# Encoder block on 8 cores: q and k of the dilated attention kept in token order, their scaling on two engines, and other waits at the FFN's start

### What is the reference?

```python
# x (32, 2048, 1024); dilated groups (window, dilation): (128,1), (512,4), (2048,16); 8 heads of 64
h = rms_norm(x, norm1_g)
proj = h @ w_in                      # dilated q/k/v, retention, memory queries, 3 gates
# dilated attention, per group g with dilation r:
q = rms_norm(p[:, :, g, 0], q_norm_g[g]);  k = rms_norm(p[:, :, g, 1], k_norm_g[g])
# positions fall into r residue classes (t -> t.reshape(b, s // r, r, h, dh)); in a class a band of +-64
scores = q k^T * 64**-0.5 - slope * distance;  o, lse = softmax(scores) v
o = sum over g of softmax_g(lse) * o_g
merged = gates[0]*(y_dil @ w_bd) + gates[1]*(y_ret @ w_br) + gates[2]*(y_mem @ w_bm)
x = x + merged @ w_out
h2 = rms_norm(x, norm2_g)
u, gate = split(h2 @ w_ffn_in)       # width 2816 each
x = x + (gelu(depthwise_conv3(u)) * gate) @ w_ffn_out
```

### What does the change do?

q and k are stored in token order, by one multiplication with plain slices, and each block now writes only its own key instead of all four; the score matmuls read keys (weights) and queries (moving) with the stride r. The scaling of q and k, and the eviction of the first group's accumulators, may be taken by ScalarE or VectorE. The modelled duration of the accumulator's additions grows by 0.4 us. In the FFN, the second row of up blocks (j = 1) and the first row of gate blocks (j = 0) wait for the end of all 16 output-projection tasks' matmuls (`Omm`); before, the former waited for the first row of up blocks and the latter for nothing but its inputs.

```diff
-def TT(out, in0, in1, op, rd, wr, fast=False):
+def TT(out, in0, in1, op, rd, wr, fast=False, more=0.0):
     return Op("vector", [lambda e: e.tensor_tensor(out=out, in0=in0, in1=in1, op=op)], rd, wr,
-              0.157 + _n(out) / (1920.0 if fast else 960.0), 0.06)
+              0.157 + more + _n(out) / (1920.0 if fast else 960.0), 0.06)
...
-                dv_ = dst.rearrange("p (c i) -> p c i", c=r)
...
-                yield Op("vector", [lambda e: e.tensor_scalar(out=qf.ap, in0=bk.ap[:], scalar1=pcol(gcol), scalar2=None, op0=ALU.mult)],
-                         bk.keys + ["par"], qf.keys, 0.69, 0.06)
+                yield (Op("vector", [lambda e: e.tensor_scalar(out=qf.ap, in0=bk.ap[:], scalar1=pcol(gcol), scalar2=None, op0=ALU.mult)],
+                          bk.keys + ["par"], qf.keys, 0.69, 0.06),
+                       ACT(qf.ap, bk.ap[:], AF.Copy, bk.keys + ["par"], qf.keys, scale=pcol(gcol)))
...
-                i0, ni = (512 * tt) // r, 512 // r
-                yield GTT(dv_[:, :, i0:i0 + ni], qf.ap.rearrange("p (i c) -> p c i", c=r), rb.ap.rearrange("p (i c) -> p c i", c=r), ALU.mult,
-                          qf.keys + rb.keys, dk_)
+                yield GTT(dst[:, 512 * tt:512 * tt + 512], qf.ap, rb.ap, ALU.mult, qf.keys + rb.keys, dk_[tt:tt + 1])
...
-                            cs = slice((cl + k4) * 128, (cl + k4 + 1) * 128)
+                            cs = slice(cl + k4, cl + k4 + r * 127 + 1, r)
...
-                        q0 = cl * nsub + 128 * m - 64
+                        q0 = 128 * m - 64
...
-                            fns.append(f_mm(bs[hh].ap[:, ii * 256 + x0:ii * 256 + x1], dk[hp, cl * nsub + 128 * m:cl * nsub + 128 * (m + 1)],
-                                            dq[hp, q0 + x0:q0 + x1], True, True))
+                            fns.append(f_mm(bs[hh].ap[:, ii * 256 + x0:ii * 256 + x1], dk[hp, cl + r * 128 * m:cl + r * (128 * m + 127) + 1:r],
+                                            dq[hp, cl + r * (q0 + x0):cl + r * (q0 + x1 - 1) + 1:r], True, True))
...
-                            yield VCOPY(avs[hh], views[hh], bn[hh].keys, acck[hh])
+                            yield EVICT(avs[hh], views[hh], bn[hh].keys, acck[hh])
...
-                            yield TT(avs[hh], avs[hh], views[hh], ALU.add, bn[hh].keys + acck[hh], acck[hh])
+                            yield TT(avs[hh], avs[hh], views[hh], ALU.add, bn[hh].keys + acck[hh], acck[hh], more=0.4)
...
+                yield CNT(16, "Omm", b)
...
             def f_u(j, tt):
...
-                if j > 0:
+                if j == 1:
+                    yield WAIT("Omm", b)
+                if j > 1:
                     yield WAIT("u", b, j - 1)
...
             def f_g(j, tt):
...
-                if j > 0:
+                if j == 0:
+                    yield WAIT("Omm", b)
+                else:
                     yield WAIT("u", b, j)
```

### Where does the old version spend its time?

One profiled execution on the slowest core, in us unless ns is written; L12 is line 12 of the kernel. 1 busy time (PEld: TensorE's weight loads), 2 busy tenths in 40 slices (PEclk: granted clock), 3 DMA queues, 4 the chain that ended last, 5 costly groups with the idle time before them and its releaser, 6 DMA issues.

```text
span 5506.9 us, 92875 instructions; the slowest of 8 cores (5492.7 to 5506.9 us)
## 1 busy us (share of the span) xinstructions
PE 5232.7 (95%) x33264; PEld 2716.6 (49%) x33264; DVE 3263.9 (59%) x4171; ACT 2553.2 (46%) x4313; POOL 639.5 (12%) x630
## 2 busy tenths in 40 slices
PE   7999999999998899999999889999999989999999
PEld 4555444444555444444455544444445654444444
DVE  4777645663388764566337875466534786546651
ACT  6768523332476852332247685233225668423320
POOL 1211110000111120000011212000001121100000
PEclk9999999999999999999999999999999999999999
DMA  7322446325522152622652215262265221436223
GB/s 142 36 26 21 58 42 142 43 37 172 87 21 28 18 67 33 148 39 37 176 81 24 26 16 67 33 153 39 32 183 73 24 26 17 65 41 146 39 43 115
DMA packets 535777, 360.10 MB, mean 65 GB/s; under 512 B 326816, under 2 KB 476832, under 8 KB 535328
## 3 DMA queue, kind: packets, MB, share of 16 engines
q0 software_dynamic: 458544, 175.27, 28.4%
q1 hardware_dynamic: 76784, 178.88, 9.9%
HBM read 460.13 MB, written 68.16 MB: 96 GB/s over the span
## 4 chain that ended last, share of the span: by engine, by line
PE 80%; DVE 7%; ACT 5%; issue 5%; DMA 2%; POOL 0%; DVEq 0%; SPq 0%; ACTq 0%; POOLq 0%
PE ps L432 79%; ACT arena L450 5%; DVE arena L458 4%; PE ps L436 1%; DVE arena L468 1%; DVE arena L1057 1%; DMA arena<-x 1%; DVE arena L481 1%; DMA arena<-w_in 1%; DMA arena<-mem 0%; ACT arena L454 0%; DMA out<-arena 0%; DVE arena L475 0%; ACT L450 0%; DMA arena<-out 0%
## 5 line engine op out<-in xcount | busy, mean ns | idle before, releaser
L432 PE MATMUL ps<-hT,arena 128*128 128x512 bf16 x13312 | 3088.6, 381 | 54.4 <-ACT arena L454 14.4
L432 PEld LDWEIGHTS ps<-hT,arena 128*128 128x128 bf16 x13312 | 1281.3, 98 | 1533.4 <-issue 118.0
L432 PE MATMUL ps<-arena 128*128 128x512 bf16 (+8 forms) x10784 | 1749.8, 314 | 114.6 <-DVE arena L458 49.3
L458 DVE TENSOR_TENSOR arena<-arena,ps 128x512 f32<-128x512 f32 (+1 forms) x1248 | 918.1, 767 | 1055.8 <-PE ps L432 835.1
L450 ACT ACTIVATE arena<-ps 128x512 bf16<-128x512 f32 (+4 forms) x1488 | 971.5, 676 | 1018.8 <-PE ps L432 999.6
L450 ACT ACTIVATE arena<-arena 128x512 f32<-128x512 f32 (+4 forms) x1008 | 791.2, 799 | 1039.2 <-DVE arena L468 559.8
L432 PEld LDWEIGHTS ps<-arena 128*128 128x128 bf16 (+2 forms) x10784 | 814.1, 98 | 922.8 <-issue 235.1
L458 DVE TENSOR_TENSOR arena<-arena 128x512 bf16<-128x512 f32 (+4 forms) x1082 | 868.6, 815 | 281.6 <-ACT arena L450 234.2
L432 PE MATMUL ps<-arena,hT 128*128 128x128 bf16 (+1 forms) x7168 | 595.3, 230 | 8.9 <-DVE arena L1057 3.4
L432 PEld LDWEIGHTS ps<-arena,hT 128*128 128x128 bf16 x7168 | 525.6, 117 | 126.5 <-issue 26.1
L502 POOL DMA_DIRECT2D arena<-w_in x264 | 235.2, 903 | 2151.8 <-PE ps L432 1776.4
(11 more groups left out here) (45 smaller groups left out, 1220.0 us busy)
## 6 DMA issues: line engine op xcount, KB each, us to landing
arena<-w_in POOLq DMA_DIRECT2D x256, 256.0 KB, 6.5
arena<-x SPq DMA_DIRECT2D x128, 512.0 KB, 5.5
arena<-w_ffn_in POOLq DMA_DIRECT2D x88, 512.0 KB, 7.9
out<-arena SPq DMA_DIRECT2D x64, 512.0 KB, 7.8
arena<-out SPq DMA_DIRECT2D x128, 256.0 KB, 3.4
out<-arena SPq DMA_DIRECT2D x128, 256.0 KB, 2.4
arena<-w_ffn_out POOLq DMA_DIRECT2D x16, 1024.0 KB, 14.6
arena<-w_in POOLq DMA_DIRECT2D x8, 1024.0 KB, 11.1
```

The source lines that it names most:

```text
L432: return lambda e: e.matmul(out, lhsT=lhsT, rhs=rhs, start=st, stop=sp)
L458: return Op("vector", [lambda e: e.tensor_tensor(out=out, in0=in0, in1=in1, op=op)], rd, wr, 0.157 + _n(out) / (1920.0 if fast else 960.0) ...
```

### How long did it take before?

| | |
|---|---|
| time, median of 3 (lowest, highest) | 5511.06 us (5508.02, 5718.92) |
| profiled execution, its own time | 5508.4 us |
| span of its slowest core | 5506.9 us |
| TensorE matmul busy | 5232.7 us, 95% |
| TensorE weight load busy | 2716.6 us, 49% |
| VectorE busy | 3263.9 us, 59% |
| ScalarE busy | 2553.2 us, 46% |
| GpSimd busy | 639.5 us, 12% |
| mean granted TensorE clock | 0.990 |

### What was predicted before the run?

TensorE, busy 95% of the span, was taken to bound the kernel, leaving some 270 us idle. The sum was 5,511 - 70 (attention relief) + 35 (strided reads) - 30 (FFN start), about 5,445 us, range 5,380 to 5,515.

### Did it help?

New time over old: 0.9941, so faster.

The changed kernel takes 5478.71 us at the median against 5511.06: a ratio of 0.9941, 95% interval 0.9922 to 0.9961, so some 32 us less. The forecast was 66 us less.

The account below looks back on a forecast made before the run.

Parts of the forecast that it names:

- the price of the strided reads: 512 score matmuls with keys and queries at stride 16: load and stream together cost 35 us, partly hidden by head pairs.
- The 65 ns forecast for a load: Strided weight load in the score matmuls: some 65 ns longer, if the stride of 16 alone makes v-projection loads slow.
- The relief in the attention stretch: Dilated-attention stretch: load taken off VectorE wins a third of TensorE's idle time, 70 us, as ScalarE fills up too.
- More of the scaling moved than forecast: Attention stretch: perhaps 40% of 384 scalings of 749 ns go to ScalarE, taking another 115 us off VectorE.
- The multiplication's part: Normalising multiplication of q and k: plain order saves about 0.5 us on some 210 strided ones, 105 us of VectorE.
- The gain at the FFN's start: Output projection to FFN: about six blocks fill the gap, 6 to 10 us per sequence, 30 us in all.

### Why the forecast of 66 us less came out as 32

**The step that failed is the price of the strided reads.** It was put at 35 us, from weight loads that get longer with stride 16, and with stride 4 free. Measured, the strides cost 60 us: with the same instructions in the same order and contiguous reads, the changed kernel takes 5419.06 instead of 5478.71 us (53 us as a mean over the cores). This is the main cause of the small gain: of TensorE's time the score matmuls take 174 us with strides and 102 without. The estimate was wrong in two ways:

- It is the moving stream that pays, not the weight load. With strided queries alone the score matmuls took 68 us more of TensorE's time, with strided keys alone 6 us more, although the strided key loads grew from 94 to 111 ns in the mean. The 65 ns forecast for a load, over 512 loads, already make 33 of the 35 us, so the stream was put at next to nothing, without a reason. The estimate rested on the only strided reads that the kernel before has, those of the values' projection, and there the strided operand is the weights; nothing in its trace priced a strided stream.
- Stride 4 is not free. Where the two heads of a pair run side by side, the time from a pair's start to the start of the matmul behind it went from about 120 to 224 ns with stride 4 (192 and 256 columns) and from 56 to 242 ns with stride 16 (128 columns), as medians over one sequence of core 5. The Trainium skill, page "SBUF — State Buffer", section "Door 1: The DMA port swizzle", says that SBUF has lines of 16 bytes and that one can stride up to 8 bf16 elements for free; by that only the stride of 16 would cost. The measurement differs for the stride of 4, and it decides.

**The weight loads were hidden almost whole.** The estimate called its 35 us partly hidden, and took nothing off for it. The Trainium skill, page "TensorE: Matmul & The Clock Gate", section "Step-by-step: what each phase is for", says that weights have a read port of their own and are loaded ahead while a matmul runs. The trace agrees here: loads 17 ns longer in the mean, over 2,304 of them 39 us, showed up as 6 us. The price of a load itself was forecast nearly right: with strided keys alone a load with stride 16 took 147 ns on core 5 instead of 94, 53 ns longer against the 65 forecast; one with stride 4 took 116.

**The relief in the attention stretch was sized about right, in part by luck.** It was put at 70 us of TensorE's idle time, called a third of 270 us, which would be 90. The changed kernel with contiguous reads is 60 us faster than the kernel before with the FFN's new waits alone (5419.06 against 5479.17 us). But as a mean over the cores with complete records the idle time fell by only 36 us between these two, from 247 to 210; some 20 us more are matmuls other than the scores that took less time, which the forecast did not count, and what shortened them was not followed. In the changed kernel, TensorE's waits for VectorE's additions and multiplications fell from 72 to 30 us and those for its scalings from 29 to 17, while its waits for ScalarE rose from 55 to 66 (core 5, against the kernel before). More of the scaling moved than forecast, 226 of 384 against 40%. ScalarE then ran at 28 of 30 us in the tightest stretch, which fits that less of the gain reached the end; no run shows it alone. The multiplication's part was near: 105 us of VectorE forecast, 95 measured (468 to 373 us). The forecast's working for it does not add up, since 192 contiguous and some 210 strided multiplications do not make the 509 of the group; the trace has 222 strided ones at 1.13 us.

**The gain at the FFN's start was right**: 30 us forecast, 29 us measured with those waits alone (ratio 0.9947, interval 0.9930 to 0.9964). The mechanism holds too: in the stretch from the output projection to the end of FFN up, TensorE's idle time over the four sequences fell from 24 to 6 us.

**The sum as measured:** 29 us from the FFN's start and 60 us from the relief, less 60 us for the strided reads, is 29 us; the change gives 32. So the net gain is about that of the FFN's start, and the layout is a loss where the other parts are in: with q and k stored by residue class again and the rest kept, the kernel takes 5446.64 us, 32 us less than the changed one. Of the 60 us of relief, 28 are the plain multiplication's: with contiguous reads in both, the kernel takes 5419.06 us with it and 5446.64 us with the strided one. The other 33 us came from the scaling and the eviction on two engines, the longer modelled addition and the new order of instructions, which no run separates. So once ScalarE has most of the scaling, the token order wins 28 us on VectorE and loses 60 on TensorE. On the kernel before, alone, the same token order came out even (5497.43 and 5513.84 us, beside 5504.61 to 5522.24).

**What stays open.** Contiguous reads save 72 us of the score matmuls' own time and 9 us of other matmuls, of which 28 us return as idle time of TensorE. The mean granted clock goes along (0.990 with strides, 0.994 without, on the same core); what sets it down there, and how much of the 81 us is the clock's, was not followed. Nor is it known whether a strided stream costs the same when it is read by all 128 partitions or without a second matmul at its side: no run has one.

### What carries over to other kernels?

Price a stride by the operand and the instruction that will read it, in a row where that same operand is strided; if the kernel has no such row, say so and widen the range instead of borrowing the price of the other operand. Moving a stride from an engine that has just been relieved to the engine that bounds the kernel was a bad trade here (28 us won, 60 lost), so count the gains of two reliefs of the same engine together, not one by one. When a change has several independent parts, time them apart: here the FFN's start carried the gain, and the relief and the strides cancelled each other.

### What did the hardware show that I had not expected?

A strided bf16 moving operand slows its matmul by far more than a strided weight load of the same size: for pairs of 64-row matmuls about 1.9 times at stride 4 and 4.3 times at stride 16 (120 to 224 ns, 56 to 242 ns), while strided keys alone gave 137 and 64 ns. On VectorE, the multiplication that read f32 operands with those strides took about 1.13 us, where contiguous ones in the same trace took 0.71 (means over 222 and 237 instructions of the kernel before, core 1). So the stride costs either engine, and here it was dearer on the one that sets the end: 60 us of the kernel's time on TensorE, 28 on VectorE.
